# Four modulation chunks summed on GpSimd, expert gathers released by the first half of the first picks

## The chip, the cores and the metric

The kernel runs on one core of a Trainium2 chip. The metric is the device time of one execution in microseconds (us). Engines: PE is the tensor engine, DVE the vector engine, ACT the scalar engine, POOL is GpSimd, SP issues most loads. All data are 32-bit floats.

## What is computed

Two transformer blocks of two layers each over one sequence of 256 tokens, width 1024. What matters here is layer 0 of the first block and the start of layer 1:

```python
sh1, sc1, g1, sh2, sc2, g2 = split(silu(c) @ ada_w[layer] + ada_b[layer], 6)   # "modulations"
h = modulate(rmsnorm(x), sh1, sc1); x = x + g1 * mixer(h)      # mLSTM mixer in layer 0
h = modulate(rmsnorm(x), sh2, sc2)
# peer_ffn: 8 heads, 2 x 128 sub-keys, 16 experts kept for each head and token
q = h @ w_q ; s = q . sub_keys ; s_top, i_top = top_k(s, 16)   # for both halves of the query
cand = s_top[0][:, None] + s_top[1][None, :] ; g_top, pos = top_k(cand, 16)
expert = i_top[0][pos // 16] * 128 + i_top[1][pos % 16]
act = gelu(peer_u[expert] . h) ; x = x + g2 * sum(softmax(g_top) * act * peer_v[expert])
```

For each of the 256 tokens 128 rows of peer_u and 128 rows of peer_v (4 KB each) are gathered, in each of two layers. Layer 1's attention also needs its own modulations and those of the shared keys and values (kv_ada_w, kv_ada_b).

## The kernel before

**Stages.** The work is a list of stages (lines 143 to 273) that each engine runs in the same order. A stage that isn't marked `soft` begins with a barrier: every engine's `leave` adds one to `stage_done` after a drain, and `enter` waits for four (PE, ACT, DVE, POOL; lines 478 to 485). The stages up to the gathers are: norm, linearT (queries and keys of the mLSTM), mixer_in (its gates, values and output gates), mlstm, headnorm, turn, linear (ma_w_out), norm, queries, weave. The weave stage isn't soft.

**Weights.** SP loads weights in units of 512 KB into a ring of six slots; a slot is reloaded when PE has counted it in `unit_used`. For a weight, ACT makes the upper part (`upper_part`, line 659), DVE the lower part by a subtraction (`lower_part`, line 673; GpSimd in some places), and PE multiplies with both (lines 1038 and 1070 for linearT and the gates, 1096 for values and output gates). DVE waits in its program order; in mixer_in its eight convolutions (one operation of line 2500 and three of line 2503 each) stand between the subtractions.

**Modulations.** The 28 chunks of 512 columns are numbered 0 to 27: 0 to 11 for layer 0, 12 to 23 for layer 1, 24 to 27 for the shared keys and values (`modulation`, line 135). Each chunk is four units of ada weights in the same ring. PE multiplies them with the condition in four groups of 32 rows (`products`, line 993), ACT copies the groups to SBUF (line 1948), PE adds them up with the bias and spreads the result over the partitions (`whole`, line 1005), ACT copies that to its place (`modulated`, line 1955). Chunks are spread over the stages as `ada=`; headnorm has 26 and 27, queries has 18 to 25. In queries two pairs of PSUM banks serve them (`spare_banks`).

**First picks.** In queries, DVE picks the experts of token tile 0 in two halves of four heads, one behind the other (`best_halves`, `best_pairs`, `chosen`, lines 2684 to 2734). `chosen` writes an array of zeros and ones of 1024 columns (line 2717), multiplies it with the places of the best (2720) and sums it along 16 columns (2722), once for the row and once for the column, and then forms the expert numbers. GpSimd makes part of the lower parts of this stage and is through with them before (lines 818 to 834).

**Weave.** GpSimd issues 1024 indirect DMAs (line 793), each of which gathers one row for each of 128 tokens, 512 KB, into a ring of 16 places (`row_at`: 12 in the arena, two in KVMOD, two in MOD). They come in eight windows of 128: peer_u and peer_v for two tiles in two layers. Each waits with `claim` for what it needs: the place to be free (from row 16 on), and before row 12, which is the first to overwrite KVMOD, for `gains_turned`: PE has turned the gains and the modulations that lie there into columns (lines 1337 to 1344). DVE forms the dot products of window 0 (line 2780) against the tile that ACT has copied into PSUM (line 2015); ACT does this behind 20 issues of small loads for the gains (lines 1981 to 1994). In window 1 PE mixes the peer_v rows (line 1364) and DVE picks for tile 1. From window 2 on the attention of layer 1 runs between the rows by a fixed table (`PACE`). SP brings 98 units of weights for it. After the weave, four feed-forward layers, two attentions and two embeddings follow. In the latent attention GpSimd scales the keys (line 804).

Of the kernel before, what the change touches and what calls it, by code (L numbers as in the profile page):

```python
# [8 lines left out]
F32 = mybir.dt.float32  # L9
# [7 lines left out]
P = 128  # L17
# [30 lines left out]
def build(nc, d):  # L48
# [3 lines left out]
    with ctx:  # L52
# [28 lines left out]
        KVMOD = sb("kvmod", [P, 2 * D])  # L81
        warm = sb("warm", [P, TW], F32R)
        groups_sum = sb("groups_sum", [P, P])
# [49 lines left out]
        SUMS = 97  # L133

# [80 lines left out]
        headnorm(MH, MV, (m_h, "ma_hnorm_g", 1.0), times=m_o, ada=(26, 27))  # L215
# [3 lines left out]
        stage("queries", weights="peer_w_q0", ada=(18, 19, 20, 21, 24, 25, 22, 23), soft=True)  # L219
# [5 lines left out]
        stage("weave", loads=loads * NT, gain=len(gains))  # L225
# [3 lines left out]
        def embed(i):  # L229
# [56 lines left out]
        keys_loaded = sem("keys_loaded")  # L286
        w_loaded = [sem(f"w_loaded{q}") for q in range(RING)]
# [16 lines left out]
                 "parts_ready", "whole_ready", "whole_taken", "claimed",  # L304
# [169 lines left out]
        def spare_banks(st):  # L474

            return {"mlstm": [(6, 7)], "mixer_in": [(6, 7)], "queries": [(0, 1), (2, 3)]}.get(st["kind"], [(4, 5), (6, 7)])

        def enter(eng, st):

            if st["n"] and not st.get("soft"):  # L480
                eng.wait_ge(stage_done, 4 * groups[st["n"]])
# [8 lines left out]
        def picking(t, score, cand, hot, rest, h0=0, heads=PH):  # L490
# [3 lines left out]
            def more(*shape):  # L494
# [5 lines left out]
                if len(shape) == 3:  # L500
# [14 lines left out]
        PICK_FIRST = [picking(0, SCORE, part(8192, PH // 2, PTOP * PTOP), part(9216, PH // 2, PTOP, PTOP),  # L515
                              A[:, 10240 + 1024 * n:11264 + 1024 * n], n * PH // 2, PH // 2) for n in range(2)]
# [162 lines left out]
        def _(sp):  # L679
# [47 lines left out]
            sp.wait_ge(stage_done, 4 * (groups[-1] + 1))  # L727
# [5 lines left out]
        def _(pool):  # L733
# [5 lines left out]
            pool.memset(warm[:, :].bitcast(F32), 1.0)  # L739
# [9 lines left out]
            for g in range(4):  # L749
# [15 lines left out]
            pool.memset(own_column[:, :, :], 0.0)  # L765
            pool.drain()
            pool.affine_select(out=own_column[:, :, :], in_=own_column[:, :, :], compare_op=ALU.not_equal, fill=1.0,
                               base=0, pattern=[[1, 32], [-1, 32]], channel_multiplier=0)
            pool.drain().then_inc(consts_ready, 1)

            def weave(st):
# [6 lines left out]
                for r in range(8 * PSLOTS):  # L778
                    w, n = r // PSLOTS, r % PSLOTS
                    layer, t, kind = window(w)  # L780
                    if kind == 0 and w and n in ((0,) if w == 2 else (0, PSLOTS // 2)):

                        claim("picked", at(st, "picked", {2: 1, 4: 2, 6: 4}[w] + (n > 0)))
# [6 lines left out]
                    if r == 12:  # L790

                        claim("gains_turned", 1)
# [2490 lines left out]
```

## Time and profile before

| | us |
|---|---|
| three runs | 2939.57, 2943.11, 2937.89 |
| median | 2939.57 |
| span of the profiled execution | 2939.4 |

The page gives no time of the profiled execution beside its span. It runs from the first to the last instruction.

| engine | busy us | share |
|---|---|---|
| PE | 2007.3 | 68% |
| DVE | 1805.0 | 61% |
| ACT | 885.9 | 30% |
| POOL | 1025.8 | 35% |

Over the span 860.00 MB are moved, 536.94 of them by the indirect DMAs. Times in the rows are us from the start of the span. A row of a timeline merges equal instructions behind one another (x2, x3): its second number is then their time together. What stands in brackets at its end is the engine's idle time before and what ended it. An engine's name with a q (ACTq) is its queue of issues.

### The profile page before, as it was taken

How to read it: one execution, taken by the hardware profiler on the slowest of the kernel's cores; microseconds unless marked ns; L12 is line 12 of the kernel's file. 1: busy time of each engine (PE TensorE's matmuls, PEld its weight loads, DVE VectorE, ACT ScalarE, POOL GpSimd, SP SyncE). 2: the span in 40 equal slices, each digit the busy share in tenths (PEclk: the TensorE clock that was granted, in tenths of full speed). 3: DMA queues.
4: the chain of work that ended last, by engine and by line, in shares of the span. 5: the costliest groups of instructions: out<-in, count | busy, mean ns of one | idle time of the engine just before them, and what ended most of it. 6: DMA issues, size and time to landing. Idle time of an engine off the chain costs nothing.

```text
span 2939.4 us, 31241 instructions
## 1 busy us (share of the span) xinstructions
PE 2007.3 (68%) x10214; PEld 1326.0 (45%) x10214; DVE 1805.0 (61%) x3268; ACT 885.9 (30%) x1397; POOL 1025.8 (35%) x1078
## 2 busy tenths in 40 slices
PE   7988700455338645468500357998899999998998
PEld 5547300112122212223100014887788878887887
DVE  3555799805791555961689403666666666765765
ACT  4433200001121010311000002555555555564555
POOL 1003277776475574665777672001000000000000
PEclk9999855788758768678855688999899999998999
DMA  7776899999999999999999996665156556542664
GB/s 266 255 289 193 338 409 410 409 409 409 409 409 409 407 405 409 400 358 409 409 409 410 410 409 258 189 186 167 44 179 186 176 164 188 174 152 78 183 190 141
DMA packets 237517, 860.00 MB, mean 293 GB/s; under 512 B 27326, under 2 KB 27812, under 8 KB 237148
## 3 DMA queue, kind: packets, MB, share of 16 engines
q0 software_dynamic: 147456, 536.94, 46.0%
q1 hardware_dynamic: 87840, 318.81, 32.7%
q10 hardware_dynamic: 2108, 2.86, 0.3%
q8 instruction: 57, 0.93, 0.1%
q14 instruction: 56, 0.46, 0.0%
HBM read 857.43 MB, written 1.05 MB: 292 GB/s over the span
## 4 chain that ended last, share of the span: by engine, by line
PE 46%; DMA 22%; DVE 12%; issue 10%; POOL 8%; ACT 2%; DVEq 1%; ACTq 0%; SPq 0%; POOLq 0%
PE ps L1605 11%; PE ps L1618 7%; DMA sb_arena<-in_peer_v,sb_arena 7%; POOL sb_arena L793 6%; DVE sb_arena L2780 6%; PE ps L1607 6%; DMA sb_arena<-in_peer_u,sb_arena 6%; DMA sb_mod<-in_peer_v,sb_arena 5%; PE ps L901 5%; PE ps L1364 3%; PE ps L1134 2%; DMA sb_w<-in_ada_w 2%; PE ps L1310 2%; PE ps L993 1%; DMA sb_kvmod<-in_peer_u,sb_arena 1%
## 5 line engine op out<-in xcount | busy, mean ns | idle before, releaser
L673 DVE TENSOR_TENSOR sb_w_lo<-sb_w,sb_w_hi 128x1024 fp32r<-128x1024 f32 (+2 forms) x386 | 455.9, 1212 | 202.4 <-ACT sb_w_hi L659 202.2
L1605 PE MATMUL ps<-sb_xT,sb_w_hi 128*128 128x512 f32 x1408 | 501.8, 399 | 0.0
L2780 DVE CUSTOM_DVE_ANT_0 sb_arena<-sb_arena,ps 128x1024 f32<-128x1024 f32 x384 | 457.5, 1218 | 69.7 <-DMA sb_arena<-in_peer_u,sb_arena 46.5
L659 ACT ACTIVATE sb_w_hi<-sb_w 128x1024 fp32r<-128x1024 f32 (+2 forms) x397 | 398.9, 1040 | 180.6 <-DMA sb_w<-in_ffn 92.4
L793 POOL DMA_INDIRECT sb_arena<-in_peer_u,sb_arena x384 | 361.5, 941 | 216.7 <-DVE sb_arena L2780 87.5
L793 POOL DMA_INDIRECT sb_arena<-in_peer_v,sb_arena x384 | 369.1, 961 | 174.7 <-issue 101.5
L1607 PE MATMUL ps<-sb_xT,sb_w_lo 128*128 128x256 f32 x1408 | 395.6, 281 | 0.0
L1364 PE MATMUL ps<-sb_arena 128*32 128x512 f32 x1536 | 247.3, 775 | 179.3 <-DMA sb_arena<-in_peer_v,sb_arena 176.6
L1605 PEld LDWEIGHTS ps<-sb_xT,sb_w_hi 128*128 128x128 f32 x1408 | 265.2, 188 | 65.0 <-issue 0.5
L1607 PEld LDWEIGHTS ps<-sb_xT,sb_w_lo 128*128 128x128 f32 x1408 | 266.5, 189 | 3.1
L1354 PE MATMUL ps<-sb_ident,sb_arena 128*128 128x128 f32 x4 | 1.9, 474 | 328.0 <-DVE sb_arena L2790 328.0
L1364 PEld LDWEIGHTS ps<-sb_arena 128*32 128x32 f32 x1536 | 55.1, 129 | 366.0 <-issue 363.0
L804 POOL TENSOR_TENSOR sb_arena<-sb_arena,sb_rs 128x512 f32<-128x512 f32 (+1 forms) x4 | 6.9, 1740 | 553.6 <-DVEq L2948 553.6
L1397 PE MATMUL ps<-sb_w,sb_w_hi_whole 128*128 128x512 f32 x384 | 181.0, 616 | 23.4 <-DMA sb_w<-in_sb_w_q 8.8
L1618 PE MATMUL ps<-sb_w_hi,sb_arena_r 128*128 128x512 f32 x672 | 194.8, 391 | 0.0
L1364 PE MATMUL ps<-sb_kvmod,sb_arena 128*32 128x512 f32 x256 | 94.3, 875 | 87.9 <-DMA sb_mod<-in_peer_v,sb_arena 87.9
L1354 PEld LDWEIGHTS ps<-sb_ident,sb_arena 128*128 128x128 f32 x4 | 0.7, 181 | 328.9 <-DVE sb_arena L2790 328.9
L1397 PEld LDWEIGHTS ps<-sb_w,sb_w_hi_whole 128*128 128x128 f32 x384 | 70.9, 194 | 134.4 <-issue 94.2
L1618 PEld LDWEIGHTS ps<-sb_w_hi,sb_arena_r 128*128 128x128 f32 x672 | 120.1, 188 | 24.6
L901 PE MATMUL ps<-sb_w_hi,sb_xT 128*128 128x512 f32 (+1 forms) x384 | 121.9, 396 | 2.3 <-DVE sb_xT L2545 2.3
L673 POOL TENSOR_TENSOR sb_w_lo<-sb_w,sb_w_hi 128x1024 fp32r<-128x1024 f32 x11 | 26.7, 2445 | 254.5 <-ACT sb_w_hi L659 254.3
L993 PE MATMUL ps<-sb_w,sb_ccol 128*32 128x512 f32 x448 | 88.6, 668 | 28.3 <-DMA sb_w<-in_ada_w 17.8
(457 smaller groups left out, 3463.2 us busy)
## 6 DMA issues: line engine op xcount, KB each, us to landing
sb_w<-in_ffn SPq DMA_DIRECT2D x264, 512.0 KB, 3.5
sb_w<-in_ada_w SPq DMA_DIRECT2D x112, 512.0 KB, 6.1
sb_w<-in_peer_w_q SPq DMA_DIRECT2D x48, 512.0 KB, 8.2
sb_w<-in_kv_w SPq DMA_DIRECT2D x32, 512.0 KB, 9.1
sb_w<-in_fox_w_in SPq DMA_DIRECT2D x24, 512.0 KB, 3.2
sb_w<-in_ma_w_vo SPq DMA_DIRECT2D x16, 512.0 KB, 6.0
sb_w<-in_sb_w_q SPq DMA_DIRECT2D x16, 512.0 KB, 13.3
sb_w<-in_sb_w_out SPq DMA_DIRECT2D x16, 512.0 KB, 13.3
```

What stands on the lines that cost most here:

```text
L659: nc.scalar.activation(columns_of(st, q, WH[:, pos % RING, :]), columns_of(st, q, W[:, pos % RING, :]), ACT.Copy).then_inc(hi_ready, 1)
L673: e.tensor_tensor(lo, w, hi.bitcast(F32), ALU.subtract).then_inc(lo_ready, 1)
L793: pool.indirect_dma_start(row_at(r), None, d[("peer_v" if kind else "peer_u") + str(layer)], bass.IndirectOffsetOnAxis(ap=(LISTED if kind ...
L901: ins = mm(PS[:, st["pairs"][q % PAIRS][t], 0:width], lhs(a, 2 * u + k, t), w[b][:, k, :], start=u + k + n == 0, stop=u == per - 1 and k = ...
L993: ins = mm(PS[32 * g:32 * g + 32, bank, :], ccol[:, kk:kk + 1].to_broadcast([P, 32]), w[:, k, :], start=kk < 4, stop=kk >= 4)
L1134: ins = mm(PS[:, pair + t, :], XT[a][:, xt + 2 * u + k, t * P:(t + 1) * P], w[b][:, k, :], start=u + k + n == 0, stop=u == kc // 2 - 1 and ...
L1364: ins = mm(PS[32 * g:32 * g + 32, c, :], WIDE[:, k, g, :], row_at(w * PSLOTS + TICK * k + g)[:, c * TW:(c + 1) * TW], start=k == 0, stop=k ...
L1397: ins = mm(PS[:, 5 + cols % 3, :], x[:, 2 * u + k, :], W[:, units % RING, k * TW:(k + 1) * TW], start=u + k == 0, stop=u == 3 and k == 1)
L1605: mm(PS[:, bank, :].rearrange("p (x s) -> p x s", x=2), w[0][:, k, :], XTB[:, k, :, :], start=k == 0, stop=k == KD - 1, skip_group_check=True)
L1607: ins = mm(PS[:, bank, 0:S], w[1][:, k, :], XT[0][:, k, :], start=False, stop=k == KD - 1, skip_group_check=True)
L1618: ins = mm(PS[:, 4 + 2 * t + half, :], f_hidden[x][:, f % 2, t * P:(t + 1) * P], w[c][:, half * TW:(half + 1) * TW], start=False, stop=Fal ...
L2780: v.tensor_tensor_reduce(out=x, in0=x, in1=PS[:, 0:2, :].rearrange("p a b -> p (a b)"), scale=1.0, scalar=0.0, op0=ALU.mult, op1=ALU.add, ...
```

## The change

- GpSimd leaves the barriers (they count three engines), and weave becomes `soft`. Gathering begins when the first half of the picks for tile 0 is complete and PE has done the last scores (`late_scored`); rows 64 on wait for the second half.
- Chunks 24 to 27 are summed by GpSimd, behind its first work in stage 0: 16 units are loaded from GpSimd's own queue into two slots of the arena, multiplied by the condition, and added up (`background`). Sums over the partitions are made by PE when the columns are turned; the bias comes as two more small loads and is added on ACT. DVE waits for `back_ready` before the first picks.
- Chunks 18 and 19 move to headnorm and are kept as single rows where the constant `warm` was; PE spreads them in the weave and ACT copies them to MOD. `warm` is filled later. Queries keeps chunks 20 to 23, with one pair of banks.
- In queries ACT copies the tile into PSUM and issues the small loads (now 22) before it takes the chunks.
- The second half of the first picks works in another place (W_HI), so that the gathers don't overwrite it.
- For the first half, DVE writes both arrays of zeros and ones (the second one into GAIN) and goes on to the second half's maxima; GpSimd multiplies and adds up (`sides`). Then DVE finishes the first half (`numbered`) and goes on.
- The mask `own_column` is made by GpSimd behind the query parts instead of at the start.

```diff
-        headnorm(MH, MV, (m_h, "ma_hnorm_g", 1.0), times=m_o, ada=(26, 27))
+        headnorm(MH, MV, (m_h, "ma_hnorm_g", 1.0), times=m_o, ada=(18, 19))
...
-        stage("queries", weights="peer_w_q0", ada=(18, 19, 20, 21, 24, 25, 22, 23), soft=True)
+        stage("queries", weights="peer_w_q0", ada=(20, 21, 22, 23), soft=True)
...
-        stage("weave", loads=loads * NT, gain=len(gains))
+        stage("weave", loads=loads * NT, gain=len(gains), soft=True)
...
+            def background():
+                units = 4 * len(BACKGROUND)
+                def load(n):
+                    pool.dma_start(BACK_SLOT[n % 2], d["ada_w1"][4 * (BACKGROUND[0] - 12) + n]).then_inc(back_loaded[n % 2], 16)
+                for n in range(2):
+                    load(n)
+                for n in range(units):
+                    u, slot = n % 4, BACK_SLOT[n % 2]
+                    pool.wait_ge(back_loaded[n % 2], 16 * (n // 2 + 1))
+                    by_row = lambda x: x.rearrange("p (k n) -> p k n", n=TW)
+                    pool.tensor_tensor(by_row(slot if u else BACK_SUM), by_row(slot),
+                                       ccol[:, 2 * u:2 * u + 2].unsqueeze(2).to_broadcast([P, 2, TW]), ALU.mult)
+                    pool.drain()
+                    if u:
+                        pool.tensor_tensor(BACK_SUM, BACK_SUM, slot, ALU.add)
+                        pool.drain()
+                    if n + 2 < units:
+                        load(n + 2)
+                    if u == 3:
+                        pool.tensor_tensor(modulation(BACKGROUND[n // 4])[0], BACK_SUM[:, 0:TW], BACK_SUM[:, TW:2 * TW], ALU.add)
+                        pool.drain().then_inc(SEM["back_ready"], 1)
...
-                    if kind == 0 and w and n in ((0,) if w == 2 else (0, PSLOTS // 2)):
-                        claim("picked", at(st, "picked", {2: 1, 4: 2, 6: 4}[w] + (n > 0)))
+                    if r == 0:
+                        claim("late_scored", 1)
+                    if kind == 0 and n in ((0,) if w == 2 else (0, PSLOTS // 2)):
+                        claim("picked", at(st, "picked", {0: -1, 2: 1, 4: 2, 6: 4}[w] + (n > 0)))
...
+                    if r == 2 * PSLOTS:
+                        claim("row_spread", len(KEPT))
+                        pool.memset(warm[:, :].bitcast(F32), 1.0)
+                        pool.drain().then_inc(consts_ready, 1)
...
+            def sides(n, which):
+                b = PICK_FIRST[n]
+                full = [P, PH // 2, PTOP, PTOP]
+                for half, out in ((0, b["exp_row"]), (1, b["exp_col"]))[0:which]:
+                    hot = b["hots"][half]
+                    pool.wait_ge(SEM["hot_ready"], 2 * n + half + 1)
+                    pool.tensor_tensor(hot, hot, b["top_atf"][:, :, half, :].unsqueeze(2).to_broadcast(full), ALU.mult)
+                    pool.drain()
+                    for width in (8, 4, 2):
+                        pool.tensor_tensor(hot[:, :, :, 0:width], hot[:, :, :, 0:width], hot[:, :, :, width:2 * width], ALU.add)
+                        pool.drain()
+                    pool.tensor_tensor(out.rearrange("p (h k o) -> p h k o", k=PTOP, o=1), hot[:, :, :, 0:1], hot[:, :, :, 1:2], ALU.add)
+                    pool.drain().then_inc(SEM["sides_ready"], 1)
...
+                own_columns()
+                sides(0, 2)
             for st in STAGES:
-                enter(pool, st)
...
-                leave(pool, st)
+                if st["n"] == 0:
+                    pool.wait_ge(SEM["h_ready"], at(st, "h_ready", NT))
+                    pool.wait_ge(SEM["cond_ready"], 1)
+                    background()
...
+                        pe.wait_ge(SEM["whole_taken"], at(st, "whole_taken"))
+                        pe.wait_ge(SEM["back_ready"], len(BACKGROUND))
+                        pe.wait_ge(gains_loaded, 16 * (len(column_gains) + 12))
...
+                tile_in_psum(0)
                 f(GATE0, mod(5), ACT.Copy)
                 act.drain()
-                modulations(st, 0, 6)
+                gains_in()
+                modulations(st)
                 top_exp(1)
-                modulations(st, 6)
...
-                for half in range(2):
-                    if half:
-                        dve.wait_ge(SEM["score_out2"], at(st, "score_out2", 1))
-                    best_halves(PICK_FIRST[half])
-                    best_pairs(PICK_FIRST[half])
-                    chosen(st, PICK_FIRST[half], half)
+                first, second = PICK_FIRST
+                best_halves(first)
+                best_pairs(first)
+                chosen(st, first, 0, helped=2)
+                dve.wait_ge(SEM["score_out2"], at(st, "score_out2", 1))
+                best_halves(second)
+                dve.wait_ge(SEM["sides_ready"], 2)
+                numbered(st, first, 0)
+                best_pairs(second)
+                chosen(st, second, 1)
```

## Rows read from the trace of the kernel before

**Rows 1.** Busy time by stretch: start:end, length, each engine, clock, DMA share, GB/s

```profile
38.00:63.00 25.00, 23.49 (x196) 23.49 (x196) 13.37 (x16) 10.79 (x14) 0.42 (x1) 1.00 0.50 147
63.00:131.00 68.00, 62.97 (x313) 43.52 (x312) 38.27 (x69) 34.13 (x49) 0.00 (x0) 1.00 0.78 263
...
300.00:320.00 20.00, 19.15 (x125) 9.93 (x125) 18.62 (x76) 5.16 (x9) 0.00 (x0) 0.91 0.68 244
320.00:350.00 30.00, 24.24 (x88) 4.38 (x84) 20.48 (x66) 6.60 (x12) 2.06 (x2) 0.99 1.03 406
350.00:360.00 10.00, 1.84 (x18) 1.88 (x18) 4.79 (x9) 1.12 (x2) 7.49 (x8) 0.50 0.97 350
360.00:500.00 140.00, 2.31 (x19) 1.95 (x19) 133.31 (x220) 4.30 (x22) 105.40 (x113) 0.50 1.03 410
...
1400.00:1780.00 380.00, 114.22 (x682) 25.13 (x674) 209.90 (x422) 7.55 (x11) 281.30 (x297) 0.68 1.03 409
```

**Rows 2.** Chain of waits, 280 to 520 us: start, us, what

```profile
344.63 1.93 PE ps L1005 x4
347.50 1.12 POOL sb_arena L793
```

**Rows 3.** Timeline of DVE around the first picks: start, us, instruction

```profile
302.87 1.23 DVE L2717 TENSOR_TENSOR sb_arena<-sb_arena,sb_iota 128x1024 f32<-128x1024 f32 x1
...
311.61 0.23 DVE L2733 TENSOR_TENSOR sb_arena<-sb_arena 128x64 f32<-128x64 f32 x1
311.95 1.65 DVE L2669 MAX8 sb_arena<-sb_arena 128x8 f32<-128x128 f32 x8
...
322.31 1.22 DVE L2695 TENSOR_TENSOR sb_arena<-sb_arena 128x1024 f32<-128x1024 f32 x1
...
341.92 0.23 DVE L2733 TENSOR_TENSOR sb_arena<-sb_arena 128x64 f32<-128x64 f32 x1
...
355.21 1.22 DVE L2780 CUSTOM_DVE_ANT_0 sb_arena<-sb_arena,ps 128x1024 f32<-128x1024 f32 x1 [13.07 <-ACT ps L2015]
```

**Rows 4.** Timeline of ACT: first small load and tile copy

```profile
347.28 0.30 ACTq L1981 DMA_DIRECT2D sb_w_hi_whole<-in_g_ffn  x1
...
353.96 1.12 ACT L2015 ACTIVATE ps<-sb_h 128x512 f32<-128x512 f32 x2 [6.78 <-issue]
```

**Rows 5.** Timeline of POOL in the latent-attention projections, near 2042 us

```profile
2042.31 1.90 POOL L804 TENSOR_TENSOR sb_arena<-sb_mod,sb_rs 128x1024 f32<-128x1024 f32 x1 [250.18 <-DVEq L2948]
2044.18 2.02 POOL L804 TENSOR_TENSOR sb_arena<-sb_arena,sb_rs 128x512 f32<-128x512 f32 x1
...
2049.01 1.13 POOL L804 TENSOR_TENSOR sb_arena<-sb_arena,sb_rs 128x512 f32<-128x512 f32 x1
```

**Rows 6.** Timeline of POOL, 200 to 400 us

```profile
277.69 7.16 POOL L673 TENSOR_TENSOR sb_w_lo<-sb_w,sb_w_hi 128x1024 fp32r<-128x1024 f32 x3 [2.00 <-ACT sb_w_hi L659]
...
287.79 4.77 POOL L673 TENSOR_TENSOR sb_w_lo<-sb_w,sb_w_hi 128x1024 fp32r<-128x1024 f32 x2
...
362.90 0.94 POOL L793 DMA_INDIRECT sb_kvmod<-in_peer_u,sb_arena  x1 [0.60 <-issue]
```

**Rows 7.** Timeline of PE: the gains turned

```profile
358.16 0.98 PE L1342 MATMUL ps<-sb_ident,sb_mod 1*128 1x1 f32 x8 [11.61 <-DMA sb_w_hi_whole<-in_mla_g_kn]
```

**Rows 8.** Timeline of DVE, 278 to 294 us

```profile
278.20 1.64 DVE L2669 MAX8 sb_arena<-sb_arena 128x8 f32<-128x128 f32 x8
...
288.42 1.86 DVE L2694 CAST sb_arena<-sb_arena 128x128 f32<-128x128 uint32 x1
290.20 3.44 DVE L2695 TENSOR_TENSOR sb_arena<-sb_arena 128x1024 f32<-128x1024 f32 x1
```

**Rows 9.** Timeline of DVE in the same stretch

```profile
2042.79 4.49 DVE L673 TENSOR_TENSOR sb_w_lo<-sb_w,sb_w_hi 128x1024 fp32r<-128x1024 f32 x2 [0.60 <-ACT sb_w_hi L659]
```

**Rows 10.** Groups of DVE instructions by line, 63 to 131 us

```profile
L673 DVE TENSOR_TENSOR sb_w_lo<-sb_w,sb_w_hi 128x1024 fp32r<-128x1024 f32 x16 | 19.6, 1223 | 21.5 <-ACT sb_w_hi L659 21.3
L2503 DVE SCALAR_TENSOR_TENSOR sb_arena<-sb_arena 128x255 f32<-128x255 f32 (+2 forms) x24 | 11.6, 483 | 2.2 <-issue 0.5
```

More of the change, by code:

```diff
@@ L133, in build @@
         SUMS = 97
+        BACKGROUND = (24, 25, 26, 27)
+        KEPT = (18, 19)
+        BACK_SLOT = [A[:, 16384 + 1024 * n:17408 + 1024 * n] for n in range(2)]
+        BACK_SUM = own_column[:, :, :].rearrange("p a b -> p (a b)")
         def modulation(c):
@@ L512, in build @@
         LATE_SCORE = PS[:, 4:8, :].rearrange("p a b -> p (a b)")
-        PICK_FIRST = [picking(0, SCORE, part(8192, PH // 2, PTOP * PTOP), part(9216, PH // 2, PTOP, PTOP),
-                              A[:, 10240 + 1024 * n:11264 + 1024 * n], n * PH // 2, PH // 2) for n in range(2)]
+        PICK_FIRST = [picking(0, SCORE, x[:, 0:1024].rearrange("p (b c) -> p b c", c=PTOP * PTOP),
+                              x[:, 1024:2048].rearrange("p (h a b) -> p h a b", a=PTOP, b=PTOP),
+                              x[:, 2048:3072], n * PH // 2, PH // 2)
+                      for n, x in enumerate((A[:, 8192:11264], WHF[:, 0:3072]))]
+        for b in PICK_FIRST:
+            b["hots"] = (b["hot"], GAIN[:, 0, :].rearrange("p (h a b) -> p h a b", a=PTOP, b=PTOP))
         KEYS_RAW = part(15488, 2, PK)
@@ L925, in prep @@
                 if st["woven"]:
+                    pe.wait_ge(consts_ready, 3)
                     keep_warm(8)
@@ L1325, in queries @@
                 key_products(1, 0, 4)
-                key_products(1, 8, 6)
-                for n in range(1, 8):
+                key_products(1, 8, 6).then_inc(SEM["late_scored"], 1)
+                for n in range(1, len(st["ada"])):
                     products(st, n)
                     whole(st, n - 1)
-                whole(st, 7)
+                whole(st, len(st["ada"]) - 1)
             def weave(st):
@@ L1952, in modulated @@
                 pairs = spare_banks(st)
-                dst, is_scale = modulation(st["ada"][n])
+                c = st["ada"][n]
+                dst, is_scale = modulation(c)
+                rows = slice(0, P)
+                if c in KEPT:
+                    rows = slice(32 * KEPT.index(c), 32 * KEPT.index(c) + 1)
+                    dst = KEPT_ROWS[rows, :]
                 act.wait_ge(SEM["whole_ready"], at(st, "whole_ready", n + 1))
-                f(dst, PS[:, pairs[n % len(pairs)][1], :], ACT.Copy, bias=1.0 if is_scale else 0.0
+                f(dst, PS[rows, pairs[n % len(pairs)][1], :], ACT.Copy, bias=1.0 if is_scale else 0.0
                   ).then_inc(SEM["whole_taken"], 1)
@@ L2714, in chosen @@
                 dve.drain()
-                hot = b["hot"]
-                for place, half, out in ((b["rowf"], 0, b["exp_row"]), (b["colf"], 1, b["exp_col"])):
-                    tt(hot, place.rearrange("p (h k) -> p h k", k=PTOP).unsqueeze(3).to_broadcast(full),
-                       iota16[:, :].unsqueeze(1).unsqueeze(1).to_broadcast(full), ALU.is_equal)
+                sides = ((b["rowf"], 0, b["exp_row"]), (b["colf"], 1, b["exp_col"]))
+                for place, half, out in sides:
+                    hot = b["hot"] if helped is None else b["hots"][half]
+                    ins = tt(hot, place.rearrange("p (h k) -> p h k", k=PTOP).unsqueeze(3).to_broadcast(full),
+                             iota16[:, :].unsqueeze(1).unsqueeze(1).to_broadcast(full), ALU.is_equal)
+                    if helped is not None and half < helped:
+                        ins.then_inc(SEM["hot_ready"], 1)
+                        continue
                     dve.drain()
```

126 lines of the change are left out of this document (85 added, 41 removed).

## The prediction

> **What bounds the kernel now.** I read four views in turn. The busy time by stretch [rows 1] shows one resource per stage. From 360 to 1780 us, while rows are gathered, the DMA engines run at a share of 1.03, 409 to 410 GB/s: the 1024 gathers of 512 KB each (0.524 MB / 409 GB/s = 1.28 us apiece) set the pace, so this stage ends when its bytes are through, and what counts is how early the engines become full and how many bytes are left then. From 63 to 131 us (the value and output projections) PE is busy 63.0 of 68 us, DVE 38.3, and the DMA share is 0.78. From 300 to 320 us the share is 0.68.
>
> The chain of waits [rows 2] shows the hand-over: the last spread product of a modulation at 344.6, then the barrier, then the first gather at 347.50. The VectorE timeline [rows 3] shows that the first half's picks had been complete at 311.8 (last write 311.61 + 0.23), the second half's at 342.15, and that the dot products began only at 355.21, for the copy of the tile into PSUM stands on ScalarE behind 20 issues of small loads, 347.28 to 353.96 [rows 4]: 0.334 us each.
>
> The span is 2939.4; the page names no other time of that execution, and the median of the runs is 2939.57, so a change of the span is carried over one to one. About 0.2% (5.9 us) is what a measurement of this kernel can tell from none.
>
> **Gathers earlier: what it brings.** The first gather now waits for the first half's picks alone. DVE writes both one-hot arrays from 302.87 on (1.23 each, to 305.3), then goes to the second half's maxima (10.2 us, from 311.95 before) and reaches its wait at 315.6. GpSimd multiplies and adds in pairs. The multiplication with a broadcast operand is 1.90 for 1024 columns [rows 5], full additions are 2.39 for 1024 [rows 6], so 512, 256, 128 and 64 columns cost about 1.2, 0.7, 0.45 and 0.3; with five drains at about 0.17 a side is 5.4, two are 10.9: 305.3 + 10.9 = 316.2. DVE's five small last steps are taken as 1.3, so the first half is complete at 317.6, and the second 20 later (322.2 to 342.2 before) at 337.6. The gather start moves from 347.5 to about 318, the first dot product from 355.2 to about 338, since the tile copy now precedes the small loads.
>
> That is 29 us, but not 29 us of time, as the engines had work there. From 300 to 360 us they moved 4.88 + 12.18 + 3.50 = 20.6 MB [rows 1]. The 16 modulation units that went elsewhere take 8.4 MB out, leaving 12.2. Until 318 I give them 3.0 MB: four loads that the first chunk frees, then little, because ScalarE now issues 22 loads (7.3 us, to 313.4) before it takes the first chunk, and with one bank pair left PE waits for that. The other 9.2 MB at 409 GB/s take 22.5 us: the state of 360 is reached at 340.5, a gain of **19.5**. The gathers may not dry up meanwhile: row 12 needs the gains turned. Chunks at about 317.5, 323.5 and 330, the last one taken at 334, then 32 small products (under 4.7, from 358.16 [rows 7] until GpSimd goes on at 362.90 [rows 6]; some 6 with 16 of them over 128 partitions) give 340 against 362.90; until then 12 gathers and about eight loads, 25 us of transfers from 318, cover it. Row 16 needs one dot product, at 339. Bounds: 30 when no idle transfer time stays in the stretch (20.5 for the units and 9.7 idle before), 10 when the gains come at 350.
>
> Costed at nothing: the mask (0.96 + 1.26 on GpSimd) moves behind the last query part, where DVE does maxima and index searches; the kept rows, the extra 16 tiny ScalarE steps and two spreads lie in the first 150 us of gathering, when PE is busy 2 us in 140 and ScalarE 4 [rows 1]; dropping GpSimd from the barriers costs nothing, since it never was last. Were that cover gone, these are under 5 us.
>
> **Four chunks on GpSimd: what it costs.** 16 units: 16 multiplications at 1.90, 12 additions at 2.39, four final ones of 512 columns at 1.2, together 30.4 + 28.7 + 4.8 = **63.9 us** of GpSimd from about 43 us (start 38, first load 4 to 5). Its own time is free, its next duty being at 202. The engine beside it isn't. The rows show that one waits for the other: with two GpSimd subtractions from 287.79 to 292.56 [rows 6], the cast on DVE took 1.86 and the addition 3.44 [rows 8], against 0.23 and the 1.22 of [rows 3]: 3.85 us lost to 4.77 of GpSimd, a rate of 0.81. At 2042 us two DVE subtractions took 4.49 instead of 2.45 beside two GpSimd multiplications (1.90 and 2.02) [rows 5, 9], 2.0 in 3.9, a rate of 0.52, and GpSimd's own 512-column operation grew from 1.13 to 2.02. Maxima are free of it (1.64 beside GpSimd [rows 8]).
>
> Of the 63.9, some 15 fall before 63 us, where DVE has idle time (busy 13.4 of 25) and PE is fed ahead. The other 49 meet the stretch of 63 to 131, where the weights go ring slot, load, ScalarE copy, DVE subtraction, PE, and DVE does 16 subtractions and 24 convolution steps (19.6 + 11.6 us [rows 10]) in a fixed order, three steps ahead of nearly each subtraction. 49 at 0.52 to 0.81 is 25 to 40 us lost on DVE; PE's idle 5 us absorb their part, leaving 20 to 35. I take 28, the middle, as no row says which rate holds. Transfers add: 0.78 of 68 us plus 12 units of 1.28 fills the stretch; I take 2 (0 to 15, the latter if each unit delayed a weight). Issuing a plain load on GpSimd has no row; between ScalarE's 0.3 [rows 4] and an indirect one's 0.94 [rows 6] it only paces GpSimd: nothing. The cost is **30**, bounds 0 and 49: nothing of the latter is made up, since no overlap joins this stretch to the gathers.
>
> By the page "SBUF — State Buffer" of the Trainium skill (section "SBUF: two separate sides"), a DVE operation with two SBUF inputs and a GpSimd operation that reads SBUF take the same port pair as an exclusive lock for the whole instruction. The rows agree for subtraction; that it holds for the convolution steps no row shows.
>
> Sum: 2939.4 - 19.5 + 30 = 2949.9, taken as **2950**.
>
> **The rivals.** (a) *Every step pays.* If each of the 24 convolution steps too lets one GpSimd operation go first, as alternation at 288 suggests, the 49 us are lost nearly whole but for what lies on idle DVE: cost 38 to 42, net +19 to +22, about 2960. The skill's rule above would have it so. For: the order is fixed and three such steps stand before nearly each subtraction. Against: GpSimd also waits for its own loads.
> (b) *Covered.* DVE is idle 30 of 68 us in the stretch; if GpSimd's operations fall there, or its loads are late enough to spread them to 200 us, the cost is 0 to 8 and the time 2920 to 2928, 2924. This is the faster side; it decides where the mixer stretch grows by less than 13 us. Against: those idle times are waits for ScalarE, part of the same ring.
> (c) *Balance.* A cost of 14 to 25 gives 2934 to 2945.
> (d) *Gathers held.* The gains come at 350 or the sides take double (two operands with steps): gain 10 or less, 2960 to 2965; if the gather start hardly moves, 2969.
>
> **How the numbers follow.** Main case 0.38 (own range 2946 to 2957), (a) 0.17, (b) 0.23, (c) 0.14, (d) 0.08. Slower 0.63, same 0.14 (all of (c)), faster 0.23. The range leaves out the lower half of (b) and the top of (a) and (d), 2 in 10: 2924 to 2964.
>
> **What would show it.** In the changed profile: GpSimd tensor operations from about 43 to about 145 us; DVE subtractions of line 673 well above 1.22 there, convolution steps above 0.48; the end of the projections at 155 to 165 instead of 131. Counted from that end, the first gather 29 us sooner than now, row 12 about 22 sooner, the transfer share 1.03 from there without a hole, and the last gather 19 to 20 sooner. If the projections end before 144 the forecast is wrong in its sign; if the DVE rows stay at 1.22, in its reason; if the last gather moves by less than 10 against the projections' end, in the gain.

## The result, and the profile after

The changed kernel takes 2954.1 us (median of 4 runs, 2951.1 to 2956.6) against 2938.7 for the kernel before on the same chip (4 runs, 2937.4 to 2943.1): a ratio of **1.0051, 95% interval 1.0037 to 1.0065**, slower by 15 us. 2950 had been forecast, range 2924 to 2964. The profiled execution has a span of 2954.7, against 2939.4. One of the ten executions of a kernel below ("no drain") took 3412.3 us at a granted clock of 0.61; the ratios leave it out.

Busy time by stretch of the changed kernel, columns as in [rows 1]:

```profile
38.00:63.00 25.00, 23.77 (x185) 23.77 (x186) 16.26 (x14) 9.91 (x13) 14.71 (x12) 0.93 0.69 217
63.00:131.00 68.00, 50.25 (x229) 34.71 (x227) 48.53 (x56) 23.93 (x35) 35.35 (x22) 0.87 0.70 239
...
320.00:350.00 30.00, 25.05 (x152) 13.28 (x150) 27.06 (x130) 10.11 (x20) 21.07 (x21) 0.83 0.58 199
350.00:360.00 10.00, 5.76 (x15) 1.13 (x12) 9.33 (x23) 1.20 (x2) 7.30 (x8) 0.69 1.02 414
360.00:500.00 140.00, 15.61 (x57) 10.57 (x56) 131.28 (x218) 9.17 (x44) 96.15 (x103) 0.50 1.02 403
...
690.00:710.00 20.00, 3.00 (x24) 0.50 (x16) 9.86 (x15) 3.85 (x6) 10.72 (x12) 0.67 0.60 210
```

From 63 to 131 us PE is busy 50.3 instead of 63.0 us and DVE 48.5 instead of 38.3, at a DMA share that has fallen: neither the products nor the transfers set that stretch any more. (The POOL column of such a row counts the issues of loads too, 0.6 us each.) The last row was not foreseen. In the kernel before, the same 20 us have

```profile
690.00:710.00 20.00, 8.08 (x18) 4.36 (x19) 19.92 (x37) 8.14 (x20) 15.12 (x17) 0.57 1.03 409
```

and in the changed kernel 390 GB/s are moved in the 20 us ahead and 412 in the 20 behind, but 210 here, in the midst of the gathers.

The DVE groups of 63 to 170 us (the projections end at 157.02 instead of 131.65, the end of the last product of their line) and GpSimd's of 38 to 200 us, columns as in [rows 10]:

```profile
L684 DVE TENSOR_TENSOR sb_w_lo<-sb_w,sb_w_hi 128x1024 fp32r<-128x1024 f32 x16 | 26.6, 1668 | 17.2 <-ACT sb_w_hi L670 17.1
L2616 DVE SCALAR_TENSOR_TENSOR sb_arena<-sb_arena 128x255 f32<-128x255 f32 (+2 forms) x24 | 20.6, 858 | 2.3 <-issue 0.5
L2613 DVE TENSOR_SCALAR sb_arena<-sb_arena 128x256 f32<-128x256 f32 x8 | 10.3, 1291 | 0.0
L2737 DVE SCALAR_TENSOR_TENSOR sb_arena<-ps,sb_arena 128x256 f32<-128x256 f32 (+1 forms) x6 | 1.9, 349 | 10.0 <-PE ps L1328 10.0
```
```profile
L803 POOL TENSOR_TENSOR sb_own_column<-sb_own_column,sb_arena 128x1024 f32<-128x1024 f32 x12 | 30.0, 2501 | 31.6 <-issue 31.6
L799 POOL TENSOR_TENSOR sb_arena<-sb_arena,sb_ccol 128x1024 f32<-128x1024 f32 x12 | 23.4, 1950 | 0.4 <-issue 0.2
L791 POOL DMA_DIRECT2D sb_arena<-in_ada_w x16 | 9.4, 589 | 8.1 <-issue 8.1
L799 POOL TENSOR_TENSOR sb_own_column<-sb_arena,sb_ccol 128x1024 f32<-128x1024 f32 x4 | 9.2, 2288 | 18.2 <-issue 14.6 <-DMA sb_arena<-in_ada_w 3.5
L808 POOL TENSOR_TENSOR sb_kvmod<-sb_own_column 128x512 f32<-128x512 f32 x4 | 5.2, 1293 | 0.2
```

L684 is line 673 of before: 16 subtractions at 1668 ns instead of 1223, 7.0 us more. The 24 convolution steps (L2616) went from 483 to 858 ns, 9.0 more, and the eight multiplications by one column in front of them (L2613) from 346 to 1291 ns, 7.5 more. Together that is 23.5 of the 25.4 us.

These means hide how it happens. A stretch of VectorE's timeline, changed kernel:

```profile
93.98 1.22 DVE L684 TENSOR_TENSOR sb_w_lo<-sb_w,sb_w_hi 128x1024 fp32r<-128x1024 f32 x1
95.12 2.48 DVE L2613 TENSOR_SCALAR sb_arena<-sb_arena 128x256 f32<-128x256 f32 x1
97.68 0.48 DVE L2616 SCALAR_TENSOR_TENSOR sb_arena<-sb_arena 128x255 f32<-128x255 f32 x1
98.66 2.15 DVE L2616 SCALAR_TENSOR_TENSOR sb_arena<-sb_arena 128x254 f32<-128x254 f32 x1 [0.50 <-issue]
```

An instruction either takes its usual time or is held for most of a GpSimd instruction. Of the 48 (16 subtractions, 24 steps, 8 multiplications) 13 are held, by 1.3 to 2.2 us and on average by 1.8, where GpSimd's own take 1.9 to 2.5; the other 35 are as fast as before. So the price is a number of instructions caught, times 1.8 us. The steps with one operand in PSUM (L2737) are not held: those of 256 columns take 424 ns beside a GpSimd tensor instruction and 423 away from one.

GpSimd's 68 us of tensor work (67.8 by the groups) did not run back to back: there are 31.6 us of idle time ahead of the additions that no other engine ends ("issue"). The timeline of GpSimd, changed kernel, has the pattern, and the hole near 690 us with it:

```profile
46.30 0.57 POOL L791 DMA_DIRECT2D sb_arena<-in_ada_w  x1 [0.75 <-issue]
46.90 1.91 POOL L799 TENSOR_TENSOR sb_arena<-sb_arena,sb_ccol 128x1024 f32<-128x1024 f32 x1
51.07 2.41 POOL L803 TENSOR_TENSOR sb_own_column<-sb_own_column,sb_arena 128x1024 f32<-128x1024 f32 x1 [2.26 <-issue]
...
343.72 1.45 POOL L842 DMA_INDIRECT sb_arena<-in_peer_u,sb_arena  x1 [2.50 <-DVEq L2858]
...
372.74 0.93 POOL L842 DMA_INDIRECT sb_kvmod<-in_peer_u,sb_arena  x1 [13.31 <-PE ps L1422]
...
681.00 0.53 POOL L840 MEMSET sb_warm<- 128x512 f32 x1
695.92 0.94 POOL L842 DMA_INDIRECT sb_arena<-in_peer_u,sb_arena  x1 [14.39 <-issue]
...
1807.05 0.93 POOL L842 DMA_INDIRECT sb_mod<-in_peer_v,sb_arena  x1 [0.30 <-issue]
```

A load issued at 46.30 is followed by a multiplication that ends at 48.81. The addition behind the drain comes at 51.07. The trace has the landing of that load at 50.89 and the end of the drain at 50.97. At 681.0 the tile `warm` is refilled, with a drain behind it, and the next gather comes 14.4 us after the refill. The last gather stands at 1807.05 instead of 1791.20: 15.9 later, of the 25.4 lost at the projections. So only 9.5 of the 19.5 were there. By the prediction's own sign ("by less than 10") the forecast of the gain was wrong here.

### The profile page after: what moved, and what is told of

It reads as the page before. It is cut to its first block, busy times and chain, and to the rows that moved or that the text cites. A ratio compares the mean times of both kernels' runs of the same rounds, so it can differ in the third digit from the quotient of the medians.

```text
span 2954.7 us, 31213 instructions
## 1 busy us (share of the span) xinstructions
PE 2004.0 (68%) x10162; PEld 1334.5 (45%) x10162; DVE 1836.7 (62%) x3264; ACT 886.5 (30%) x1409; POOL 1114.5 (38%) x1137
## 4 chain that ended last, share of the span: by engine, by line
PE 41%; DMA 19%; DVE 15%; issue 11%; POOL 8%; ACT 2%; DVEq 2%; ACTq 1%; SPq 0%; POOLq 0%
PE ps L1689 11%; PE ps L1702 7%; DVE sb_arena L2909 7%; DMA sb_arena<-in_peer_u,sb_arena 7%; DMA sb_mod<-in_peer_v,sb_arena 6%; POOL sb_arena L842 6%; PE ps L1691 6%; PE ps L971 5%; DMA sb_arena<-in_peer_v,sb_arena 4%; PE ps L1448 3%; DVE sb_w_lo L684 2%; POOL sb_kvmod L842 1%; DMA sb_w<-in_ada_w 1%; POOL sb_mod L842 1%; PE ps L1205 1%
## 5 line engine op out<-in xcount | busy, mean ns | idle before, releaser
L684 DVE TENSOR_TENSOR sb_w_lo<-sb_w,sb_w_hi 128x1024 fp32r<-128x1024 f32 (+2 forms) x386 | 466.6, 1240 | 188.4 <-ACT sb_w_hi L670 188.1
L1448 PE MATMUL ps<-sb_arena 128*32 128x512 f32 x1536 | 257.2, 802 | 193.6 <-DMA sb_arena<-in_peer_v,sb_arena 190.9
L1448 PE MATMUL ps<-sb_kvmod,sb_arena 128*32 128x512 f32 x256 | 80.0, 754 | 75.9 <-DMA sb_mod<-in_peer_v,sb_arena 75.9
L1702 PE MATMUL ps<-sb_w_lo,sb_arena_r 128*128 128x512 f32 x336 | 104.1, 391 | 0.0
```

Of the source, the lines that this page charges most:

```text
L684: e.tensor_tensor(lo, w, hi.bitcast(F32), ALU.subtract).then_inc(lo_ready, 1)
L1448: ins = mm(PS[32 * g:32 * g + 32, c, :], WIDE[:, k, g, :], row_at(w * PSLOTS + TICK * k + g)[:, c * TW:(c + 1) * TW], start=k == 0, stop=k ...
L1702: ins = mm(PS[:, 4 + 2 * t + half, :], f_hidden[x][:, f % 2, t * P:(t + 1) * P], w[c][:, half * TW:(half + 1) * TW], start=False, stop=Fal ...
```

## The experiments

Theory: (1) GpSimd's tensor instructions hold VectorE up beside the projections, some 22 us; (2) the drain at row 256 waits for the gathers under way, 8 to 10 us; (3) without it the earlier gathers bring what was forecast. Rivals: the 8.4 MB of background loads are what delays; the hole is a wait for row places; the gathers' own stretch gives the gain back. Eleven more kernels ran; their figures stand in one table. "Picks" is VectorE's copy of the last scores (277.42 in the kernel before), the other events are as above; the ratio is to the kernel before on the same chip. The medians come from more than one chip, so kernels are compared by their ratios. An event is that of one profiled execution: the changed kernel, "no drain" and "sides on VectorE" have the same instructions up to the picks, and their projections end at 157.0, 151.0 and 152.4. A single event beside the background work is therefore known to some 3 us either way.

| kernel | ratio (95%) | median | projections end | picks | first gather | last gather |
|---|---|---|---|---|---|---|
| before | 1 | 2938.7 | 131.65 | 277.42 | 347.50 | 1791.20 |
| changed | 1.0051 (1.0037 to 1.0065) | 2954.1 | 157.02 | 302.16 | 343.72 | 1807.05 |
| no drain | 1.0021 (1.0007 to 1.0036) | 2944.4 | 150.95 | 295.80 | 337.38 | 1790.98 |
| no background | 0.9979 (0.9966 to 0.9991) | 2931.6 | 133.79 | 277.59 | 319.24 | 1783.52 |
| loads only | 0.9987 (0.9977 to 0.9996) | 2934.9 | 138.09 | 280.02 | 322.25 | 1788.28 |
| tensor work only | 1.0066 (1.005 to 1.0083) | 2956.5 | 162.05 | 304.88 | 346.48 | 1808.05 |
| no background, no drain | 0.9941 (0.9922 to 0.9959) | 2920.9 | 133.83 | 276.04 | 317.70 | 1774.14 |
| all behind the projections, no drain | 1.0047 (1.0032 to 1.0063) | 2953.2 | 132.35 | 306.08 | 348.35 | 1806.16 |
| sides on VectorE, no drain | 1.0039 (1.0022 to 1.0056) | 2946.3 | 152.40 | 298.91 | 334.26 | 1797.56 |
| own semaphore, no drain | 1.0066 (1.0046 to 1.0087) | 2955.7 | 168.77 | 310.20 | 352.45 | 1806.65 |
| divided 8, 4, 4, no drain | 0.998 (0.997 to 0.9991) | 2932.3 | 133.12 | 283.34 | 325.61 | 1781.53 |
| divided 4, 4, 4, 4, no drain | 0.9967 (0.9957 to 0.9978) | 2929.6 | 130.30 | 279.39 | 321.65 | 1778.80 |
| before, with a drain | 1.0025 (1.0014 to 1.0036) | 2945.5 | 132.20 | 273.47 | 343.74 | 1795.00 |

**The drain taken away.**

```diff
-    pool.memset(warm[:, :].bitcast(F32), 1.0)
-    pool.drain().then_inc(consts_ready, 1)
+    pool.memset(warm[:, :].bitcast(F32), 1.0).then_inc(consts_ready, 1)
```

> The changed kernel, but the refill of the constant tile on GpSimd at row 256 signals from the memset itself, with no drain behind it. Theory (GpSimd's drain lasts until every gather it has issued has landed, so no new row is asked for over some 14 us): the 14.39 us idle before row 256's gather falls to under 2 us, the stretch 690 to 710 us moves over 380 GB/s instead of 210, and the end comes 6 to 10 us sooner than the changed kernel's 2954.1, at 2944 to 2948. Rival (the idle time belongs to the claim of the two spread rows or of free row places, which stay): the hole stays and the time is within 2 us of 2954.

GpSimd's timeline and the stretch by busy time, in this kernel:

```profile
672.51 0.55 POOL L840 MEMSET sb_warm<- 128x512 f32 x1
673.22 0.95 POOL L841 DMA_INDIRECT sb_arena<-in_peer_u,sb_arena  x1 [0.16 <-issue]
```
```profile
690.00:710.00 20.00, 7.57 (x15) 4.08 (x16) 19.92 (x36) 8.45 (x21) 15.17 (x16) 0.50 1.03 409
```

The 14.39 us are 0.16, the transfers run at 409 GB/s throughout, and the ratio falls by 0.0030: 8.8 us. The claims stayed, so the rival falls. In the profiled execution the projections end 19.3 us later than in the kernel before and the last gather 0.2 sooner: a gain of 19.5, the forecast's figure.

**A drain put into the kernel before**, ahead of row 256's gather, and nothing else:

```diff
+    if r == 2 * PSLOTS:
+        pool.drain()
```

> The kernel before with one instruction more: a drain of GpSimd ahead of row 256's gather, where the changed kernel has its own. Theory (the drain waits until every gather under way has landed): some 14 us without a new request, 690 to 710 us or the stretch behind it at little over half the rate, and 8 to 10 us more: 2945 to 2949. Rival (the memset or the claim is what waits): within 2 us of the kernel before.

```profile
667.88 0.94 POOL L796 DMA_INDIRECT sb_mod<-in_peer_v,sb_arena  x1 [0.30 <-issue]
683.43 0.94 POOL L796 DMA_INDIRECT sb_arena<-in_peer_u,sb_arena  x1 [14.61 <-issue]
```

The same idle time, 14.61 us, with no memset ahead of it, and 7.3 us more by the ratio, a little under the 8 to 10 expected. The hole lies somewhat earlier than expected: the 20 us from 670 on move 201 GB/s. From first to last gather it takes 1451.3 us instead of 1443.7. The profiled execution happened to reach the gathers 3.8 us sooner than that of the kernel before; the length of the phase does not depend on it.

**The background work taken apart.** First all of it left out:

```diff
-    background()
+    pool.sem_inc(SEM["back_ready"], len(BACKGROUND))
```

> The changed kernel without its background work: neither the 16 loads nor the tensor instructions of the four chunks; their sums are left out and the four vectors are zero. Theory: the projections end at 130 to 134 us instead of 157.0, and everything behind is sooner by the same 24 to 26 us: 2928 to 2931. Rival (the gathers' own stretch or the total bytes set the end, so a sooner start is given back): 2935 or more.

(It also fills the places of the four vectors with zeros.) The projections end at 133.8, as expected; the ratio is lower than the changed kernel's by 0.0072, 21 us. Then the loads alone (the tensor instructions of `background` deleted), and the tensor work alone:

```diff
-    pool.wait_ge(back_loaded[n % 2], 16 * (n // 2 + 1))
+    pool.wait_ge(back_loaded[n % 2], 16)
...
-    if n + 2 < units:
-        load(n + 2)
```

> The changed kernel with the 16 loads of the background work, issued at the same places behind their waits, but without its tensor instructions (those sums are left out, the four vectors are zero). Theory (GpSimd's tensor instructions hold up VectorE, the transfers cost next to nothing): projections end at 131 to 135 us, time 2928 to 2933. Rival (the 8.4 MB in a stretch where the projections' weights also come are what delays): at least half of the 25 us stays, projections end at 144 us or later, time 2941 or more.

> The changed kernel with all tensor instructions of the background work but only its first two loads (the sums then take the same two units again and again, so the four vectors are wrong). Theory: most of the delay stays: projections end at 146 to 158 us, time 2943 to 2954; GpSimd's work is done by about 120 us since nothing paces it, and VectorE's lower parts, convolution steps and one-input multiplications cost about 1.6, 0.9 to 1.2 and 1.3 us each while it lasts. Rival (the transfers are the cause): projections end by 138 us and the time is under 2936. On the drain: the idle time before each addition (31.6 us in all in the changed kernel) falls to under 5 us if a drain waits for loads under way, and stays if the drain is slow by itself.

The loads cost 4.3 us at the projections' end (138.1, where 131 to 135 had been expected and 144 by the rival) and 0.0008 in the ratio, 2.4 us, within the intervals' width. The tensor work alone costs all, and more: 162.05, 28.3 us over the kernel without background, and 2956.5, both above the expected bands. GpSimd's groups say why:

```profile
L803 POOL TENSOR_TENSOR sb_own_column<-sb_own_column,sb_arena 128x1024 f32<-128x1024 f32 x12 | 30.7, 2557 | 2.1 <-issue 0.5
L799 POOL TENSOR_TENSOR sb_arena<-sb_arena,sb_ccol 128x1024 f32<-128x1024 f32 x12 | 28.3, 2362 | 1.9 <-issue 0.3
```
```profile
63.00:131.00 68.00, 43.87 (x201) 30.80 (x199) 56.39 (x41) 21.55 (x30) 54.83 (x26) 0.80 0.44 146
```

The idle time ahead of the additions fell from 31.6 to 2.1 us: with the same drains and no loads under way, a drain is short. So all that was left of GpSimd's work, 54.8 us, met the projections, and 17 of the 48 VectorE instructions were held. The loads' rival is refuted.

**The floor: neither background nor drain.**

> The changed kernel without the background work (four chunks left out, their vectors zero) and without the drain at row 256. Theory (drain and background add up, and without either the whole of the earlier gathers is a gain of about 19.5 us on the kernel before): projections end at 131 to 134 us, no hole at row 256, time 2919 to 2924. Rival (with the gathers early, something in their stretch gives part of it back): 2927 or more.

2920.9, in the expected band. The two costs add up within the intervals, and the earlier gathers are worth 0.0059 of the time, 17.3 us (12 to 23 by the interval); the last gather is 17.1 sooner.

**The pace kept, the drains replaced.** With the drain at row 256 gone, each step of the background waits on a semaphore that the step before raises:

```diff
-    pool.tensor_tensor(BACK_SUM, BACK_SUM, slot, ALU.add)
-    pool.drain()
+    pool.tensor_tensor(BACK_SUM, BACK_SUM, slot, ALU.add).then_inc(SEM["back_step"], 1)
+    pool.wait_ge(SEM["back_step"], step[0])
```

> No drain at row 256, and the background work stands where the change put it, but its steps wait on a semaphore that GpSimd's own instructions raise instead of on drains. Theory (only drains wait for loads under way): the idle time before the additions falls from 31.6 us to under 4, the background ends at 115 to 145 us instead of 173.7, paced by its loads; the projections' end moves by less than 5 us, since the same 64 us of tensor work meet VectorE, and the time is 2940 to 2948. Rival (the spacing that the drains gave is what kept the cost down): projections end at 162 us or later, time over 2950.

```profile
L807 POOL TENSOR_TENSOR sb_own_column<-sb_own_column,sb_arena 128x1024 f32<-128x1024 f32 x12 | 30.5, 2541 | 0.9
```
```profile
63.00:131.00 68.00, 39.04 (x157) 26.82 (x156) 54.32 (x30) 18.92 (x24) 57.66 (x37) 0.77 0.64 221
```

The idle time goes (0.9 us), so drains and loads under way are what made it. But the theory's time was wrong and the rival's right: projections end at 168.8, time 2955.7. By the ratios, of two kernels without the drain at row 256, own semaphores cost 0.0045 more than the drains in the background did, 13 us, and the projections end 12 to 18 us later (168.8 against 157.0, 151.0 and 152.4).

What the drains did is shown only in part. They slowed GpSimd down, so that some of its work came behind the projections: from 63 us to their end GpSimd is busy 49.7 us in the changed kernel (43.2 and 44.6 in the two with the same background) against 57.7 here. And fewer VectorE instructions were held: 13 (9 and 11) of the 48 against 16. Counted to 131 us the difference looks larger (35.4 against 57.7), but the slower kernel's projections go on to 157, and GpSimd's work beside them. Why a given instruction is caught was not settled. So one behaviour has two opposite effects: the drain at row 256 cost 7 to 11 us, and those in the background saved about 13.

**The sides back on VectorE** (`helped` left out, as in the second half; no drain):

> No drain at row 256, and the two sums over one-hot arrays of the first half stand on VectorE again, as in the second half. Theory (row 12, which waits for the turned gains, decides when the stream of rows is under way, so the sides' place hardly matters): against the background's end the first gather comes 4 to 8 us sooner than in the changed kernel, the first dot product 4 to 8 us later, and the time is within 3 us of the kernel without the drain (2944.4). Rival (the sides on GpSimd carry part of the gain): 5 us or more later than that, 2949 or more.

The first gather is 6.2 us sooner against the picks (35.4 us behind them, 41.6 with GpSimd's help), yet the last gather is 3.5 later against them (1498.7 us behind the picks, 1495.2). The first dot product is 64.5 us behind the picks instead of 60.6, 4 later as expected. Row 12's gather waited 19.85 us for the turned gains instead of 7.16, and PE waited 6.4 us for the chunks' loads, which now come behind the first gathers, instead of 3.9. But in the changed kernel row 12 comes as late against the picks (70.6 us) as here (70.5), so that this is a matter of the execution too. The ratio differs by 0.0018, 5 us, with intervals that overlap, and the median lies within the 3 us of the theory: whether the help of GpSimd is worth anything is not settled.

**The work moved.** All sixteen units behind the projections, with own semaphores and no drain at row 256:

```diff
-    if st["n"] == 0:
-        pool.wait_ge(SEM["h_ready"], at(st, "h_ready", NT))
-        pool.wait_ge(SEM["cond_ready"], 1)
+    if st["kind"] == "mlstm":
+        pool.wait_ge(stage_done, 3 * groups[st["n"]])
         background()
```

> No drain at row 256, and the background work begins when the mixer's projections have ended, with a semaphore of GpSimd's own between its instructions instead of drains. All four chunks are computed. Theory (the price is VectorE's where VectorE bounds, and in the stages behind the projections it is busy half of the time): projections end at 131 to 134 us, GpSimd's part ends at 200 to 220 us, the picks begin 5 to 15 us later than in the kernel before, time 2926 to 2937. Rival (VectorE's small steps in those stages are on the chain too, or the 8.4 MB meet transfers that already take 0.9 of the engines): 20 us or more later at the picks, time 2941 or more.

```profile
228.47 1.26 POOL L812 TENSOR_TENSOR sb_kvmod<-sb_own_column 128x512 f32<-128x512 f32 x1
229.81 2.34 POOL L684 TENSOR_TENSOR sb_w_lo<-sb_w,sb_w_hi 128x1024 fp32r<-128x1024 f32 x1
```
```profile
210.00:220.00 10.00, 3.67 (x16) 3.27 (x16) 3.20 (x5) 8.17 (x10) 9.19 (x8) 0.50 0.35 106
220.00:230.00 10.00, 0.00 (x0) 0.00 (x0) 0.00 (x0) 0.00 (x0) 9.61 (x6) 0.50 0.14 52
```

The time is the rival's, 2953.2, but mostly for another cause than either text names. ScalarE reaches the first copy of the output product's weights at 210.50, 11.1 us later than in the floor kernel (199.37): that much I put down to VectorE and transfers, which no run separates. Then, from 220 to 230 us every engine but GpSimd stands still. GpSimd's own subtraction for the output product, at 200.50 in the floor kernel, is queued behind the last units and comes at 229.81, 29.3 later, and the picks 30.0. So the units were divided, with that subtraction and the next one ahead of the later parts:

```diff
+SPREAD = (0, 0, 0, 9, 0, 4, 0, 4)
...
+    for _ in range(SPREAD[st["n"]]):
+        next(chunks)
```

> No drain at row 256, all four chunks computed, own semaphores instead of drains, and the sixteen units divided: none beside the projections, nine from the projections' end on, four behind GpSimd's lower part for the output product, three behind its lower part for the queries' weights, so that no lower part queues behind them. Theory (in the kernel that began all units behind the projections, 11 us were lost to transfers and VectorE and 20 us to the lower part that stood behind the last units): projections end at 131 to 134 us, the first gather at 322 to 332 us against 317.7 without the work and 348.4 with it in one piece, time 2925 to 2935, so below both kernels. Rival (VectorE's work in these stages pays as it does in the projections): 2940 or more.

> As the kernel that divides the sixteen units, but five of them stand where the change had all sixteen, four behind the projections' end, four and three in the other two places. Theory (a unit beside the projections costs 21 to 25 us / 16 = 1.3 to 1.6 us, more than one behind them): projections end at 138 to 144 us, time 3 to 8 us above the kernel with none there. Rival (the first units, before VectorE's work grows dense, are free, and the transfers behind the projections are what is dear): faster than that kernel.

(Own semaphores in both. The first step of the generator only issues the first two loads, so the units are divided 8, 4, 4 and 4, 4, 4, 4, not as those texts count them.) **Both beat the two kernels**: 0.998 and 0.9967, 6 and 10 us under the kernel before, 21 and 25 under the changed one. The divided work still has a price: against the floor kernel's 0.9941 it is 11 and 8 us. Against the expectation, the kernel with four units beside the start of the projections is no slower than the one without (by 0.0013 faster, with intervals that overlap), and its projections end at 130.3. The busy time of the kernel with four places:

```profile
38.00:63.00 25.00, 23.86 (x199) 23.86 (x199) 20.88 (x15) 10.42 (x14) 20.29 (x13) 1.00 0.74 247
63.00:131.00 68.00, 63.31 (x312) 43.35 (x310) 38.03 (x68) 34.73 (x50) 2.01 (x3) 1.00 0.80 273
```

From 38 to 63 us GpSimd works 20.3 us, VectorE's busy time grows from 13.4 to 20.9, and PE's stays (23.9, 23.5 before). From 63 to 131 all is as before, and none of the 48 VectorE instructions is held.

## Why the prediction was right, and where it was not

**The sign and the size** came out, in part by luck: +10.5 forecast, +15.4 by the medians (+15.0 by the ratio). By the table's ratios: background +21 (changed against no background) to +23.5 (no drain against floor), gathers -17, drain +7 to +11. The middles give 22.3 - 17.3 + 9 = +14. The price of the background was too large by 8, the gain of the gathers by 2, and the drain's 9 was missing; they nearly cancelled. The main mechanism, VectorE held up by GpSimd beside the projections, is the one that was forecast.

**Gathers earlier, 19.5.** The arithmetic of bytes held: 19.5 against the projections' end in the profile without the drain, 17.3 by the floor's time. Against the shift of the picks (24.7) the first gather came 28.5 us sooner (29 forecast) and the first dot product, at 363.59, 16.4 (17 forecast). But in the changed kernel only 9.5 were left. The step that failed is "the transfer share 1.03 from there without a hole". In "costed at nothing" I moved the refill of `warm` to row 256 without naming its drain as a wait. It is queued in front of the instructions that feed the bounding resource, and it lasts until the last of the gathers under way has landed (692.66; it ends at 695.16): 14.4 us without a request, of which 7 to 11 reach the end (four comparisons: 8.8, 11.2, 7.3, and 7.6 in the phase's length).

**Row 12** was too hopeful: 22 us sooner forecast, 14.9 found against the shift (372.74). Two steps were mis-sized. The chunks were taken by 362.4, 337.7 against the shift, 4 later than my 334: PE waited three times for a chunk's load, 0.5 to 2.1 us, as these now share the engines with gathers. And the 32 small products took 9.5 us, not 6: the timeline of PE has

```profile
362.46 1.01 PE L1420 MATMUL ps<-sb_ident,sb_mod 1*128 1x1 f32 x8 [0.69 <-ACT sb_mod L2076]
363.40 3.58 PE L1418 MATMUL ps<-sb_ones,sb_kvmod 128*128 128x1 f32 x16
```

eight sums over 128 partitions (recorded as sixteen products) take 3.58 where eight of one row take 1.0. The granted clock is 0.50 there. In the kernel without the drain the first eight sums stand from 352.89 to 354.84, at 1.00, and take 1.95. Twelve rows did not quite cover it: from 370 to 380 us the rate fell to 342 and 315 GB/s, worth about 2 us.

**Four chunks on GpSimd, 30.** Measured 25.4 at the projections' end (19.3 and 20.8 in the other two profiles of the same background) and 21 to 23.5 in time. The 28 had been worked out for work back to back, 49 us of it between 63 and 131. The kernels that run it so (tensor work only, own semaphore) have 55 and 58 us there and lose 28 and 35 at the projections, against 133.8 without the work: rates of 0.52 and 0.61 in a step that had 0.52 to 0.81. In the changed kernel the drains stretched the work to 173.65 us instead of 145. Up to the projections' end it has 49.7 us and loses 23.2, a rate of 0.47; the two profiles of the same background have 0.40 and 0.42. "It only paces GpSimd: nothing" is the step that failed, in the kernel's favour: a plain load takes 0.59 us to issue, but with a drain behind it, it holds the next tensor instruction until it has landed. The 2 us for transfers agree with the 2.4 found, which is within the noise.

**The rivals.** (a) has its mechanism: convolution steps wait too, and so do the multiplications with one column, which I had not counted. Its price (38 to 42) was too high, since not every step pays: 13 of the 48 instructions were held, 1.8 us each, and 16 in the kernel with own semaphores. The Trainium skill (page "SBUF — State Buffer", section "Who interferes with whom") counts a one-input multiplication among the operations that can run in a mode that takes both port pairs, and so waits for GpSimd; the trace agrees, 346 to 1291 ns on average. Its rule for two SBUF inputs, quoted in the prediction for the subtraction, holds for the convolution steps as well (483 to 858), which no row had shown. (b), a stretch that covers the work, is false for this place. It holds from 38 to 63 us. Behind the projections, in portions of four units, 8 us are left, the upper end of what (b) allows. (c), a cost of 14 to 25, is what the background work came to (22.3 in the middle), and its time, 2934 to 2945, is that of the kernel without the drain (2944.4): the main case's number came out because of a drain that it did not count. The gain left in the changed kernel, 9.5, is of (d)'s size (10 or less), but by the drain and not by (d)'s causes: the place of row 12 that (d) names, 350, is 348.0 here against the shift, with about 2 us lost.

## What to carry to other kernels

Count a drain on GpSimd as a wait for all transfers that it has issued, and signal from the instruction itself or from a semaphore of its own where only that result is wanted. Work given to GpSimd is paid for by VectorE, so its price is its place: put it where VectorE has idle time that nothing waits for, in portions, each behind what GpSimd itself owes the next product. A mean hides how the price arises: count the single instructions that were held. When two terms of opposite sign are forecast, test each alone: the sum here was near, though a term of 9 us was missing and another was 8 too large.

## What the runs showed that had not been expected

- A drain on GpSimd lasts as long as its transfers: 14.39, 14.61 and (without background) 14.08 us idle with gathers under way, 31.6 us in all behind plain loads, 2.1 us in all without loads. Behind a plain load it ends 0.08 us after the landing (50.97 and 50.89), behind gathers 2.50 us after (695.16 and 692.66; 672.18 and 669.68 without background). Whether the other engines' drains do so was not tried.
- VectorE's multiplication of one SBUF tensor with a column waits for GpSimd (346 to 1291 ns, 1296 in the kernel without the drain). Its maxima do not (eight of 128 columns beside GpSimd's sides: 278 ns each, as without), nor do steps with an operand in PSUM (424 and 423).
- Less spacing is not better: the kernel whose background ended at 128 us had its projections end 18 us later than the one whose background ended at 188 (168.8 against 150.95).
- Executions of one kernel differ where GpSimd and VectorE interleave: that without the drain has a median of 2944.4, and its profiled execution took 2941.3. Which instructions fall together in each was not settled; the delay of the projections goes with the time for which VectorE's 48 instructions were held (16.5, 18.2, 23.7, 25.4 and 27.5 us of it for delays of 17.1, 18.6, 23.2, 28.3 and 35.0).
